# Band attention: the value products move from third to first place in TensorE's step

## What was changed

In each pass of TensorE's loop the value products of step j-3 are issued first, ahead of the scores of step j and the turning of step j-2, and no longer between the turning and the piece of the projection. The programs of the other engines, the buffers and the lags stay as they are.

```diff
             project(0, 0, ALL)
             project(1, 0, ALL)
             for j in range(NP + APPLY_LAG):
+                if j >= APPLY_LAG:
+                    apply(j - APPLY_LAG)
                 if j < NP:
                     scores(j)
                 if 0 <= j - TURN_LAG < NP:
                     turn(j - TURN_LAG)
-                if j >= APPLY_LAG:
-                    apply(j - APPLY_LAG)
                 if j < NP and share(j):
                     project(*share(j))
```

## The computation

```python
# S = 1024, L = 128, dh = 64, nb = 8, 16 query heads, 4 key/value heads
def windowed_gqa_sink(h, w_qkv, w_o, sink, rel_bias):
    qkv = h @ w_qkv
    ...
    k_band = jnp.concatenate([kp[:, :-2], kp[:, 1:-1], kp[:, 2:]], axis=2)
    v_band = jnp.concatenate([vp[:, :-2], vp[:, 1:-1], vp[:, 2:]], axis=2)
    scores = jnp.einsum('bnqhgd,bnkhd->bnhgqk', q, k_band).astype(jnp.float32) * (dh ** -0.5)
    ...
    logits = jnp.where(mask[None, :, None, None], scores + bias[None, None], jnp.float32(-1e30))
    ...
    p = jax.nn.softmax(jnp.concatenate([logits, sink_l], axis=-1), axis=-1)[..., :-1]
    out = jnp.einsum('bnhgqk,bnkhd->bnqhgd', p.astype(v_band.dtype), v_band)
    return out.reshape(B, S, ATT_Q_HEADS * dh) @ w_o
```

## Where the time went without the edit

| what | value |
|---|---|
| time, median of three runs | 2944.74 us (2943.74 to 2947.03) |
| the profiled execution's own time | 2944.73 us |
| its span in the profile | 2942.9 us |
| TensorE matmuls busy | 2817.6 us (96%) |
| VectorE busy | 1850.1 us (63%) |
| ScalarE busy | 1286.0 us (44%) |
| GpSimd busy | 566.8 us (19%) |

### Profiler output for the unedited kernel

One profiled execution on the slowest core, in us unless ns is written; L12 is line 12 of the kernel. 1 busy time (PEld: TensorE's weight loads), 2 busy tenths in 40 slices (PEclk: granted clock), 3 DMA queues, 4 the chain that ended last, 5 costly groups with the idle time before them and its releaser, 6 DMA issues. The chain is left out here.

```text
span 2942.9 us, 37821 instructions
## 1 busy us (share of the span) xinstructions
PE 2817.6 (96%) x14123; PEld 2267.7 (77%) x14123; DVE 1850.1 (63%) x2960; ACT 1286.0 (44%) x2032; POOL 566.8 (19%) x378
## 2 busy tenths in 40 slices
PE   7999998999999999899999999999999998999999
PEld 4766675778887777677988788888878767888886
DVE  6355687778878568836555222454431347999997
ACT  4355544642223232334444312222211236899995
POOL 1000010000001445211000222212122112534443
PEclk9999999999999999999999999999999998999999
DMA  6000054564445747423101222110322225788774
GB/s 253 30 22 15 8 226 167 184 230 158 167 145 194 279 175 272 150 102 124 36 24 57 79 72 101 36 50 29 106 72 73 106 102 208 252 270 276 253 264 169
DMA packets 116407, 407.32 MB, mean 138 GB/s; under 512 B 23556, under 2 KB 29988, under 8 KB 104736
## 3 DMA queue, kind: packets, MB, share of 16 engines
q1 hardware_dynamic: 82104, 348.82, 32.9%
q10 hardware_dynamic: 16440, 39.98, 3.7%
q0 software_dynamic: 17712, 16.52, 2.6%
HBM read 402.05 MB, written 82.66 MB: 165 GB/s over the span
## 5 line engine op out<-in xcount | busy, mean ns | idle before, releaser
L646 PE MATMUL psum<-ff_g,ffo_w_split 128*128 128x512 f32 x1056 | 252.9, 399 | 15.7 <-POOL ffo_w_split L566 10.0
L566 POOL TENSOR_TENSOR ffo_w_split<-ffo_w_raw,ffo_w_split 128x352 fp32r<-128x352 f32 x120 | 133.8, 1145 | 607.8 <-ACT ffo_w_split L511 607.8
L646 PEld LDWEIGHTS psum<-ff_g,ffo_w_split 128*128 128x128 f32 x1056 | 201.1, 192 | 62.5 <-POOL ffo_w_split L566 13.2
L4216 DVE TENSOR_TENSOR ex_g_lo<-ex_g_raw,ex_g_hi 128x1024 fp32r<-128x1024 f32 x188 | 220.9, 1216 | 1.0 <-ACT ex_g_hi L4153 0.9
L1027 PE MATMUL psum<-fi_t_sum_hi,fi_w_sum 128*128 128x512 f32 x704 | 220.3, 389 | 0.0
L4153 ACT CAST ex_g_hi<-ex_g_raw 128x1024 fp32r<-128x1024 f32 x188 | 191.8, 1052 | 1.8 <-PE psum L4096 1.8
L1027 PEld LDWEIGHTS psum<-fi_t_sum_hi,fi_w_sum 128*128 128x128 f32 x704 | 132.1, 188 | 27.6
L4094 PE MATMUL psum<-ex_g_hi,ex_x_hi 128*128 128x512 f32 x376 | 151.0, 402 | 0.0
L4096 PE MATMUL psum<-ex_g_hi,ex_x_lo 128*128 128x512 f32 x376 | 147.1, 391 | 0.0
L4095 PE MATMUL psum<-ex_g_lo,ex_x_hi 128*128 128x512 f32 x376 | 146.9, 391 | 0.0
L1027 PE MATMUL psum<-fi_t_sum_lo,fi_w_sum 128*128 128x512 f32 x352 | 136.9, 389 | 0.0
(11 more groups left out here) (659 smaller groups left out, 7560.2 us busy)
## 6 DMA issues: line engine op xcount, KB each, us to landing
ex_g_raw<-in_w_experts_gu_dram SPq DMA_DIRECT2D x32, 2048.0 KB, 8.7
ex_d_raw<-in_w_experts_d_dram SPq DMA_DIRECT2D x32, 1024.0 KB, 9.5
fi_raw<-in_ffn_in_dram SPq DMA_DIRECT2D x22, 1024.0 KB, 5.5
ffo_w_raw<-in_ffn_out_dram SPq DMA_DIRECT2D x31, 704.0 KB, 5.8
wom_w<-in_mod_w_dram SPq DMA_DIRECT2D x8, 2048.0 KB, 8.1
fi_first_raw<-in_ffn_in_dram SPq DMA_DIRECT2D x22, 512.0 KB, 4.2
ff_g<-fi_g SPq DMA_DIRECT2D x43, 256.0 KB, 2.0
ml_raw<-in_w_ml_dram SPq DMA_DIRECT2D x16, 512.0 KB, 5.1
```

The lines of the kernel that those rows point to most:

```text
L566: last = nc.gpsimd.tensor_tensor(w_lo[:, v % 2, cols], w_raw[:, v % 2, cols], w_hi[:, v % 2, cols].bitcast(F32), ALU.subtract)
L646: mm = nc.tensor.matmul(chip.psum[:, 2 * u + h, :], w[:, v % 2, k * P:(k + 1) * P], (a[u] if isinstance(a, tuple) else a)[:, c * n_kc + k, ...
L4216: nc.vector.tensor_tensor(cols(g_lo, n), cols(raw.g_raw[i % 3], n), cols(g_hi, n).bitcast(F32), ALU.subtract).then_inc(q["g_lo_made"], 1)
```

## Measured

The kernel now needs 1.4% more time.

| what | before | after |
|---|---|---|
| time, median | 2945.17 us (2943.74 to 2947.03, 4 runs) | 2985.62 us (2983.81 to 2988.10, 4 runs) |
| span of the profiled execution | 2942.9 us | 2983.8 us |
| scores of step 0 start | 103.81 us | 102.02 us |
| scores of step 63 start | 372.45 us | 407.62 us |
| first matmul of the stage behind | 381.15 us | 419.60 us |

The ratio is 1.0136 with a 95% interval of 1.0123 to 1.0148. From the first scores to the first matmul of the next stage the two traces differ by (419.60 - 102.02) - (381.15 - 103.81) = 40.24 us, which accounts for the change of the time (40.45 us).

What follows compares the result with a forecast made beforehand. The prediction took TensorE to set the pace before, and afterwards the row from scores through ScalarE's copies and value products to bound each step at 5.1 or 4.65 us. 5 + 5 + 5 + 17 + 3 = +35 us gave 2980 us, range 2965 to 2992.

Steps and rivals of the forecast that it cites:

- the last nine steps: Band attention's end without projection: eight intervals of 2.8 us, two become about 4.65 and six 5.1, +17 us.
- The row up to the end of the copies: In a full step, from the start of scores to the end of ScalarE's copies of turned probabilities: 4.13 us.
- the release: Between the end of ScalarE's copies and the start of the value products on TensorE: some 0.15 us, an estimate.
- the steps with seven matmuls: Seven steps with seven projection matmuls, about 0.7 shorter on TensorE: 4.25 us against 5.1, +5 us.
- the drain: Behind the last scores of the band attention: draining three steps in single file adds about 3 us.
- the ends of the three groups: Three steps without a projection at the ends of head groups: from about 3 to 4.65 us, +5 us.
- the first term: In the 45 steps with ten projection matmuls, 5.1 us stands against 4.95, or the two tie: +5 us.
- the change removes no work: TensorE's band attention: pieces sum to the step as before, one dependency tightens; no gain counted, faster given 0.03.
- The strongest way to the other side: Copies end before moved products are due, even without projection, and shorter-lived probability buffers remove waits: about 2943 us; faster 0.03.

## Review

### Why the prediction was right, and what it left out

The change made the kernel 40 us slower (2945.17 to 2985.62 us). The prediction said 2980 us, within 2965 to 2992.

**The main cause: TensorE's value products waited for a copy that stood in ScalarE's queue behind exponentials that need the newest scores.** The prediction named this row: scores, statistics on VectorE, exponentials, copy, value products, next scores. In the trace of the changed kernel a full step starts its scores at 200.76 us, its exponentials at 202.69 and 203.43, the copies at 204.05, the value products at 204.94 and the next scores at 205.74. Over the stage TensorE was idle for 39.7 us in front of the value products until that copy had come, and for none before. That this is the cause is shown by two runs that keep the new order on TensorE. With the value products one more step behind, the kernel took 2935.38 us. With the lag of three kept and the copies put ahead of the exponentials in ScalarE's queue, it took 2937.85 us. Either takes the whole 40 us away.

**Where it costs: the steps without a projection.** The prediction put 17 us into the last nine steps, from step times of 2.8 us before and 4.65 to 5.1 after. The traces give 22.75 us before and 42.75 after from the scores of step 55 to those of step 63, +20.0. With the new order from step 55 on alone, the kernel took 2973.13 us, 26 us above before, two thirds of the loss. In the steps with ten projection matmuls the prediction had 5.1 us against 4.95; full steps are 4.98 to 4.99. The row up to the end of the copies took 4.13 us, as predicted; the release that the prediction estimated at 0.15 us took 0.05. Its +5 for these steps, +5 for the steps with seven matmuls and +3 for the drain are measured as +5.4, +4.5 and +3.3; its +5 for the ends of the three groups as +7.1.

**Luck in the first term.** The +5 for the steps with ten matmuls was reckoned from 0.15 us in each of 45 steps, or a tie. The full steps grew by only 0.03 us. What made up for it is that nine of the 45 steps have eight projection matmuls and not ten, which the prediction missed: they were 4.28 to 4.51 us long before and 4.55 to 4.99 after, since the row through ScalarE doesn't get shorter with the projection, and they make 3.7 of the +5.4.

**What was left out of the terms: the clock.** The prediction saw that TensorE would be idle half the time in the last steps, and took its work there at full speed. The granted clock was 1.00 until 372 us; behind two waits of 2.08 us in steps of 4.40 us it was 0.50 (1.2 GHz) over 374 to 376 us, and it swung between the two levels to the end of the stage. Scores of three blocks took 1.59 us in place of 0.92, and steps 5.7 in place of 4.99. With six matmuls of no use put into each of the last eight steps the clock stayed at 1.00 and the last steps took 37.85 us, 4.9 less; the kernel took 2979.15 us. So the wait itself cost 15.1 us where the prediction had 17, the clock 4.9 where it had nothing, and the two errors cancel in part. The drain took 1.5 us less in that run too: half of its +3.3 is the clock. The ends of two of the three head groups show the same in the changed kernel: behind one wait of 2.09 us the next step was 6.13 us long, at a granted clock of 0.76 over 175 to 182 us. In the run with the added matmuls, none of which stand there, the clock stayed at 1.00 over one such end (250 to 262 us), and the step took 4.57, 1.6 us less. The Trainium skill, "TensorE: Matmul & The Clock Gate", section "HAM oscillation — how this bites in real kernels", says of a loop in which TensorE waits for a DMA in each round that the wait brings its clock to half and that the next round then starts slow. The trace agrees in kind, with waits for a copy in place of a DMA and a granted clock of 0.50 behind two of them.

**The step that failed without showing: "the change removes no work", and so no gain.** The prediction took the four pieces on TensorE as equally long in any order. They aren't. With the wait taken out of the way by one more step of lag, the new order takes 4.75 us a full step, against 4.95 before, and the kernel is 10 us faster than before (ratio 0.9965, 0.9953 to 0.9978). The lag isn't what gives it: with the lag of three and the copies moved ahead, full steps took 4.74 us. So the result is a sum of two terms of opposite sign. From the first scores to the first matmul of the next stage the changed kernel takes 317.58 us, the kernel before 277.34 and the new order with one more step of lag 265.82: the new order gives 11.5 us and the wait with its clock costs 51.8. The prediction was near because its wait was measured from the trace of before as a whole step's length, which the order's gain doesn't enter: a step that waits for ScalarE is 4.99 us long however short TensorE's pieces are.

**What the order gives.** Scores use 64 rows of the array, value products 64 columns, turning and projection all 128x128. Before, each of the four borders in a step was between different shapes, and each had 0.17 to 0.55 us without a weight load before it. The new order has turning and projection side by side, and there the gap is gone: turning lasts 0.63 us up to the projection, 0.80 up to the value products before. With one more step of lag the kernel took 2935.38 us; a wait already fulfilled, put between turning and projection, left the time at 2934.73 us, and with the two swapped, so that turning, which has to wait for VectorE, stands second, it was 2935.59 us. So neither fulfilled waits nor which of the two comes first explains it. That the array has to run empty between shapes is argued from this, not shown: no run changed the shape of a piece and nothing else. The Trainium skill, "TensorEngine Tiling (Array Packing)", section "Tiling Modes", says that changing the tiling mode drains TensorE; the runs agree with it as far as they go, with 0.17 us of idle time at this border and 0.20 us a step. The page gives no price.

**The strongest way to the other side** was that ScalarE and VectorE run ahead, so that the copies are made in time even where there is no projection. They don't: in the last eight steps of the changed kernel ScalarE was idle for 2.17 to 3.63 us before each step's first exponential until the statistics came, and TensorE for 1.79 to 2.46 us until the copy came.

**Left open.** The profiled span grew by 40.9 us and the stage by 40.2. The scores of step 0 started 1.8 us earlier in the profiled run of the changed kernel, ahead of anything that the change touches, and the rest of the program took 2.5 us more. A part of that may be the clock, which was granted 0.84 of full speed in the first 10.4 us behind the stage, and 1.00 there before. Both are within what runs of the same kernel differ by (2943.74 to 2947.03 us), and weren't followed.

### What to carry to other kernels

Before a consumer is moved forward in one engine's order, write down what stands ahead of its producer in the producer's own queue. A copy that needs only old data is as late as the newest data that an instruction ahead of it waits for; then the lag or the order in that queue has to move with the consumer, and either alone was enough here (2935.38 and 2937.85 us against 2985.62). Look first at the steps without filler work, since the same row that hides in a step of 4.95 us made 4.4 to 5.7 us out of steps of 2.8. Count the filler in each step, too: the last piece of a projection can be shorter than the others, and there the row shows first. And when TensorE alternates between matmuls that use part of the array and all of it, try putting those of one shape side by side: here the order with one border fewer in some 50 steps was worth 10 us.

### What the runs showed of the hardware that was not expected

- Between two pieces that both use the whole 128x128 array there is no gap in these traces. At a border with 64-row or 64-column matmuls the weight loads stand still for 0.17 to 0.55 us (0.17 in front of and behind the value products, 0.55 between three-block scores and turning), waits or not.
- One wait of 2.09 us was enough for the next step to run with a lowered clock (0.76 over 175 to 182 us in place of 1.00), in two of three such places of the changed kernel; in a kernel with the same waits the clock stayed at 1.00 over 250 to 262 us. So the same wait costs 0 or 1.6 us.
- 48 matmuls that nobody needs made the last eight steps 4.9 us shorter and the drain 1.5 us shorter, with the clock at 1.00 in place of 0.61 to 0.83.
